# The means of the latents' squares: one f32 product replaced by two float32r products of halves

## The edit

The sums of squares are split: ScalarE copies a sum into float32r (`squares_hi`), VectorE subtracts this from the sum (`squares_lo`), and TensorE sums the two halves over the partitions with two float32r products into one bank. The halves lie in place of the squares (`sq_half` is the same memory as `sq`, typed float32r; `to_halves` only holds the space ahead of it). The matrix of equal entries becomes float32r as well, rounded by a copy on GpSimd. `squares_hi` stands in ScalarE's queue behind splits and evictions, and `squares_lo` in VectorE's behind the sums.

```diff
--- before.py
+++ after.py
@@ -91,7 +91,8 @@
         self.ident = sb("ident", [P, P], F32)
         self.ident16 = sb("ident16", [P, P], BF16)
         self.mask = sb("mask", [P, P], BF16)
-        self.mean_mat = sb("mean_mat", [P, P], F32)
+        self.mean_r = sb("mean_mat", [P, P], F32R)
+        self.mean_mat = self.mean_r[:].bitcast(F32)
         self.eps = sb("eps", [P, 1], F32)
         self.prm_t = sb("prm_t", [P, R_END], F32)
         self.taps_t = sb("taps_t", [P, KT * TAPS], F32)
@@ -166,6 +167,10 @@
     MEAN_BANK = [4, 5, 6, 7, 6, 7, 2, 3]
     KEY = PRE - 1
     KHALF = 2 * TC
+    with ExitStack() as qctx:
+        sb = lambda n, s, d: qctx.enter_context(nc.sbuf_tensor(n, s, d))
+        sb("to_halves", [P, KT * GCOLS + 4 * KT * P + PAD + S], F32)
+        sq_half = sb("sq_halves", [P, S], F32R)[:].rearrange("p (i t n) -> p i t n", i=2, t=LT)
     with ExitStack() as ctx:
         sb = lambda n, s, d: ctx.enter_context(nc.sbuf_tensor(n, s, d))
         sems = []
@@ -588,6 +593,10 @@
                         act.wait_ge(scaled, n - 1)
                     act.activation(sq[:, n % 2], lat[:, :, chunk(c)], ACT.Square).then_inc(squared, 1)
 
+                def squares_hi(n):
+                    act.wait_ge(summed, n + 1)
+                    act.activation(sq_half[:, n % 2, 1, :], sq[:, n % 2, 0, :], ACT.Copy).then_inc(sums_done, 1)
+
                 def root(n):
 
                     act.wait_ge(mean_mm, n + 1)
@@ -629,6 +638,8 @@
                         if c < 2:
                             square(c)
                 split_hi(2)
+                squares_hi(0)
+                squares_hi(1)
                 evict(0, NC_ - 1)
                 evict(1, NC_ - 1)
                 split_hi(3)
@@ -649,10 +660,14 @@
                     hi_of(c)
                     act.wait_ge(part_lo_done, c + 1)
                     evict(2, c)
+                    if c < 2:
+                        squares_hi(c + 2)
                 for c in range(NC_):
                     evict(3, c)
                     if c < 2:
                         square(NC_ + c)
+                squares_hi(NC_)
+                squares_hi(NC_ + 1)
                 split_hi(5)
                 for h in range(2):
                     act.wait_ge(chunk_mm, mm_no(KEY, 2 * h + 1))
@@ -721,8 +736,9 @@
                             act.wait_ge(part_hi_out, 16 * NC_)
                             act.wait_ge(part_lo_out, 16 * NC_)
                             act.activation(kr_hi, ang[0:ROPE, :], ACT.Copy).then_inc(kr_split, 1)
-                            hi_of(NC_)
-                            hi_of(NC_ + 1)
+                            for n in (NC_, NC_ + 1):
+                                hi_of(n)
+                                squares_hi(n + 2)
                         if tile == TAIL + 2 and c == 0:
                             ln_roots()
                         if (tile, c) == (LAST - 1, NC_ - 1):
@@ -801,14 +817,16 @@
             def _(pool):
                 pool.memset(k.ident[:], 0.0).then_inc(consts, 1)
                 pool.memset(k.mask[:], 0.0).then_inc(consts, 1)
-                pool.memset(k.mean_mat[:], 1.0 / D).then_inc(consts, 1)
+                mean_entry = k.taps_t[:, 0:P]
+                pool.memset(mean_entry, 1.0 / D).then_inc(consts, 1)
                 pool.memset(k.eps[:], EPS).then_inc(consts, 1)
                 pool.wait_ge(consts, 4)
                 pool.affine_select(out=k.ident[:], in_=k.ident[:], compare_op=ALU.not_equal, fill=1.0, base=0,
                                    pattern=[[-1, P]], channel_multiplier=1).then_inc(consts, 1)
                 pool.affine_select(out=k.mask[:], in_=k.mask[:], compare_op=ALU.is_ge, fill=NEG, base=0,
                                    pattern=[[-1, P]], channel_multiplier=1).then_inc(consts, 1)
-                pool.wait_ge(consts, 6)
+                pool.tensor_copy(k.mean_r[:], mean_entry).then_inc(consts, 1)
+                pool.wait_ge(consts, 7)
                 pool.tensor_copy(k.ident16[:], k.ident[:]).then_inc(consts, 1)
                 pool.memset(halfpi[:], TWO_PI / 4).then_inc(filled, 1)
                 pool.memset(u[:, 0:PAD], 0.0).then_inc(filled, 1)
@@ -943,8 +961,15 @@
                     dve.tensor_tensor(sq[:, n % 2, 0, :], sq[:, n % 2, 0, :], sq[:, n % 2, 1, :],
                                       ALU.add).then_inc(summed, 1)
 
-                sum_squares(0)
-                sum_squares(1)
+                def squares_lo(n):
+                    dve.wait_ge(sums_done, TT + n + 1)
+                    dve.tensor_tensor(sq_half[:, n % 2, 0, :], sq[:, n % 2, 0, :], sq_half[:, n % 2, 1, :].bitcast(F32),
+                                      ALU.subtract).then_inc(h_lo_done, 1)
+
+                for n in range(2):
+                    sum_squares(n)
+                for n in range(2):
+                    squares_lo(n)
                 def normalise(n):
 
                     a, c = divmod(n, NC_)
@@ -976,9 +1001,12 @@
                             dve.wait_ge(angle_step, n)
                         angle().then_inc(angle_step, 1)
 
-                for c in range(2):
-                    normalise(c)
-                    sum_squares(c + 2)
+                normalise(0)
+                sum_squares(2)
+                normalise(1)
+                squares_lo(2)
+                sum_squares(3)
+                squares_lo(3)
                 angles()
                 for c in range(2, NC_):
                     normalise(c)
@@ -999,6 +1027,8 @@
                 gate_piece(0)
                 sum_squares(NC_)
                 sum_squares(NC_ + 1)
+                squares_lo(NC_)
+                squares_lo(NC_ + 1)
 
                 dve.wait_ge(trig_out, 16)
                 dve.wait_ge(gate_step, KT)
@@ -1019,8 +1049,10 @@
                 dve.wait_ge(kr_split, 1)
                 dve.tensor_tensor(ang[0:ROPE, :], ang[0:ROPE, :], kr_hi.bitcast(F32), ALU.subtract).then_inc(kr_split, 1)
                 sum_squares(NC_ + 2)
+                squares_lo(NC_ + 2)
                 normalise(NC_ + 1)
                 sum_squares(NC_ + 3)
+                squares_lo(NC_ + 3)
                 for n in (NC_ + 2, NC_ + 3):
                     normalise(n)
                 dve.wait_ge(kr_out, 32)
@@ -1196,7 +1228,7 @@
                         mm = pe.transpose(ps[:, b, j * P:(j + 1) * P], at, k.ident[:])
                     mm.then_inc(x_turned, 1)
 
-                pe.wait_ge(consts, 6)
+                pe.wait_ge(consts, 7)
                 pe.wait_ge(c_in, 16)
                 pe.transpose(ps_par[:, C_COL:C_COL + KT], prm[R_C:R_C + KT, :],
                              k.ident[0:KT, 0:KT]).then_inc(c_turned, 1)
@@ -1231,14 +1263,15 @@
 
                 def mean_of(n):
                     b = MEAN_BANK[n]
-                    pe.wait_ge(summed, n + 1)
+                    pe.wait_ge(h_lo_done, N_PIECE + n + 1)
                     if n < NC_:
                         pe.wait_ge(chunk_out, out_no(1, n))
                     elif n < NC_ + 2:
                         pe.wait_ge(chunk_out, out_no(3, b - NC_))
                     else:
                         pe.wait_ge(kpe_step, 2)
-                    pe.matmul(ps[:, b, :], k.mean_mat[:], sq[:, n % 2, 0, :], start=True, stop=True).then_inc(mean_mm, 1)
+                    pe.matmul(ps[:, b, :], k.mean_r[:], sq_half[:, n % 2, 1, :], start=True, stop=False)
+                    pe.matmul(ps[:, b, :], k.mean_r[:], sq_half[:, n % 2, 0, :], start=False, stop=True).then_inc(mean_mm, 1)
 
                 MEANS = {(2, 0): (0, 1), (3, 0): (2,), (3, 1): (3,), (5, 0): (4, 5), (6, 0): (6,), (6, 1): (7,)}
                 ROOTS = {(3, c): c + 1 for c in range(NC_)}
```

## The computation

```python
def rms_norm(x, w):
    xf = x.astype(jnp.float32)
    y = xf * lax.rsqrt(jnp.mean(xf * xf, axis=-1, keepdims=True) + EPS)
    return (y * w.astype(jnp.float32)).astype(x.dtype)

h = rms_norm(x, norm_w[l]) * (1.0 + scale[:, None, :]) + shift[:, None, :]   # 2048 x 1024
proj = h @ w_in[l]
a_val, a_glu, a_gate, cq, ckv, k_pe, b_gate, g_a, g_b = jnp.split(proj, split_points, axis=-1)
...
q = (rms_norm(cq, q_norm_w[l]) @ w_uq[l])      # cq: 2048 x 256
kv = (rms_norm(ckv, kv_norm_w[l]) @ w_ukv[l])  # ckv: 2048 x 256
...   # convolution branch, causal attention over 8 heads, gates, output projections, final norm
```

## Where the time went without the edit

| | |
|---|---|
| time, median of 3 runs | 2596.09 us (2595.48 to 2596.93) |
| the profiled execution | 2595.87 us, span 2594.0 us |
| TensorE busy | 2535.4 us, 98% |
| VectorE busy | 1709.9 us, 66% |
| ScalarE busy | 875.0 us, 34% |
| GpSimd busy | 689.2 us, 27% |
| granted clock of TensorE, mean | 0.998 |

### One profiled run, no edit

How to read it: one execution, slowest core, us unless ns; L and a number is a source line. 1 busy time by engine, 2 the same in 40 slices (tenths; PEclk the granted TensorE clock), 3 DMA queues, 4 the chain that set the end, 5 groups by cost and what they waited for, 6 DMA issues and landing times. The chain is left out here.

```text
span 2594.0 us, 30760 instructions
## 1 busy us (share of the span) xinstructions
PE 2535.4 (98%) x12058; PEld 2092.6 (81%) x12058; DVE 1709.9 (66%) x2025; ACT 875.0 (34%) x1735; POOL 689.2 (27%) x621
## 2 busy tenths in 40 slices
PE   5999999999999999999999999999999999999998
PEld 4788888888888888788878888888888788888887
DVE  5678787989889898657466676676677522223343
ACT  3552111111111111133455655655656521111221
POOL 2223111111111111133133333333344310323422
PEclk9999999999999999999999999999999999999999
DMA  8023321313213121179824214214213264757532
GB/s 310 25 94 122 91 57 58 91 49 90 57 58 90 49 83 57 62 242 305 297 100 143 82 68 139 82 68 138 82 69 103 84 229 138 224 203 234 188 138 81
DMA packets 193180, 316.48 MB, mean 122 GB/s; under 512 B 14249, under 2 KB 107501, under 8 KB 182412
## 3 DMA queue, kind: packets, MB, share of 16 engines
q1 hardware_dynamic: 183164, 289.08, 34.2%
q0 software_dynamic: 5120, 16.78, 2.0%
q10 hardware_dynamic: 4752, 8.65, 0.9%
HBM read 207.52 MB, written 106.95 MB: 121 GB/s over the span
## 5 line engine op out<-in xcount | busy, mean ns | idle before, releaser
L52 PE MATMUL ps_proj<-h_hi,w_hi 128*128 128x512 f32 x1664 | 655.5, 394 | 9.2 <-DVE h_lo L937 6.8
L54 PE MATMUL ps_proj<-h_hi,w_lo 128*128 128x512 f32 x1664 | 648.8, 390 | 0.0
L53 PE MATMUL ps_proj<-h_lo,w_hi 128*128 128x512 f32 x1664 | 648.7, 390 | 0.0
L1046 DVE SCALAR_TENSOR_TENSOR acc<-u,taps_t,acc 128x2048 f32<-128x2048 f32 x240 | 628.9, 2621 | 8.5
L829 POOL TENSOR_TENSOR w_lo<-raw,w_hi 128x1024 fp32r<-128x1024 f32 x52 | 175.0, 3365 | 808.2 <-ACT w_hi L558 808.2
L52 PEld LDWEIGHTS ps_proj<-h_hi,w_hi 128*128 128x128 f32 x1664 | 312.9, 188 | 77.1 <-issue 7.5
L54 PEld LDWEIGHTS ps_proj<-h_hi,w_lo 128*128 128x128 f32 x1664 | 313.0, 188 | 65.6
L53 PEld LDWEIGHTS ps_proj<-h_lo,w_hi 128*128 128x128 f32 x1664 | 313.2, 188 | 65.3 <-issue 1.9
L2033 POOL TENSOR_SCALAR prob<-prob,rinv 128x512 f32<-128x512 f32 (+2 forms) x320 | 199.8, 642 | 348.3 <-DVE rinv L1916 345.3
L1977 DVE TENSOR_TENSOR pt_lo<-ps_t,pt_hi 128x512 fp32r<-128x512 f32 (+1 forms) x320 | 192.7, 607 | 76.6 <-ACT pt_hi L1894 72.8
L1960 DVE TENSOR_REDUCE nmax<-ps_ring 128x1 f32<-128x512 f32 (+3 forms) x288 | 176.2, 622 | 95.0 <-PE ps_ring L1760 77.0
(11 more groups left out here) (272 smaller groups left out, 4044.4 us busy)
## 6 DMA issues: line engine op xcount, KB each, us to landing
qlat<-qlat_dram SPq DMA_DIRECT2D x32, 1024.0 KB, 7.6
raw<-in_w_in_dram SPq DMA_DIRECT2D x52, 512.0 KB, 6.4
under_h<-in_w_ada_dram SPq DMA_DIRECT2D x8, 1024.0 KB, 10.7
ga_dram<-lat SPq DMA_DIRECT2D x8, 1024.0 KB, 5.0
gb_dram<-lat SPq DMA_DIRECT2D x8, 1024.0 KB, 5.2
agate_dram<-lat SPq DMA_DIRECT2D x8, 1024.0 KB, 5.0
conv_dram<-acc SPq DMA_DIRECT2D x8, 1024.0 KB, 3.9
v_dram<-v_st SPq DMA_DIRECT2D x4, 2048.0 KB, 8.9
```

Source lines behind the costliest of these rows:

```text
L52: pe.matmul(out, wh, xh, start=first, stop=False)
L53: pe.matmul(out, wh, xl, start=False, stop=False)
L54: return pe.matmul(out, wl, xh, start=False, stop=last)
L1046: dve.scalar_tensor_tensor(acc[:], u[:, n:n + S], tap(n), acc[:], ALU.mult, ALU.add).then_inc(conv_tap if n < TAPS - 1 else conv_done, 1)
```

## Timing with the edit

Change in run time: +0.18%.

The changed kernel takes 2601.18 us, the median of 14 runs (2598.42 to 2603.04), against 2596.16 us of the kernel before in 14 runs on the same chip: a ratio of 1.0018, 95% interval 1.0011 to 1.0026. That is 5.0 us or 0.19% slower, clear of the noise. The profiled execution took 2602.21 us.

A forecast was written before the change was run, and what follows sets the result against it. TensorE was taken to set the time, its inputs arriving just before need. Its 3.2 us gain was outweighed by later operands, about +2.3 us net after mean 7 and not given back: 2598.2 us, range 2594.5 to 2601.5.

The forecast's parts named there:

- a fall of the clock: If TensorE's clock falls in the new gaps, some 3 us come on top of the forecast time.
- two nets: TensorE's forecast net delays: about +1.2 us after means 4 and 5, about +2.3 us after mean 7.
- The gain of the products: On TensorE, two new-type products replace two f32 passes: 0.40 us saved a mean, 3.2 us for all eight.
- Means 0 and 1: Their added ScalarE and VectorE work was to fit in, since TensorE waits there for a weight anyway.
- The weight of tile 5: GpSimd's low half of it moves some 2.6 us to 177.9, so TensorE waits before means 4 and 5.
- the term for means 6 and 7: Tile 6: mean 7's halves ready near 208.5 us, TensorE there at 206.6; net about +2.3 us after mean 7.
- The float32r matrix with its copy: Rival in the experiments: time is lost in the head, before any mean; about 2598.2 us; no chance given.
- The amount of added work: Rival in the experiments: extra ScalarE and VectorE work costs wherever it stands; 2599.5 us with six means split; no chance given.

## Review

### Why the range held and the sum fell short

The main cause of the slower time is that TensorE waits ahead of the means of the squares in its seventh tile (tile 6), 1.45 us for mean 6 and 3.61 us for mean 7, and then runs eight products at half its clock. With these two means put back to one f32 product each the kernel took 2595.84 us, and with these two alone split 2602.91 us, against 2596.52 us before and 2601.18 us for the whole change. The waits come from VectorE's subtractions for the low halves, which GpSimd held up (2.4 us each in place of 0.69): with GpSimd's subtraction of the latent cut to one column, and nothing moved, the kernel took 2596.15 us, and 1.81 us of the two waits were left.

**The forecast as a whole.** It was no change worth the name: 2598.2 us, 2.1 us above before, with a range from 2594.5 to 2601.5. The kernel is 5.0 us slower (ratio 1.0018, 1.0011 to 1.0026). The time lies in the range and, by its middle, just within the 0.2%; the side was right, the size not. That the range held owes something to luck: 2601.18 us lies 0.3 us inside its end. The sum with the 3 us that the forecast set on a fall of the clock, 2601.2, meets the measured time by chance, since that fall cost 1.6 us in the kernel's trace, and the errors went both ways: too much was counted at means 4 and 5, too little at 6 and 7. The forecast's two nets are also not quite what its terms give: 177.9 less 176.17, less two gains of 0.40, is +0.9 us and not +1.2 after mean 5, and 208.5 less 206.03, less 0.40, is +2.1 and not +2.3 after mean 7. That decides nothing.

**The gain of the products was right.** Forecast were 0.40 us a mean, from 1.02 to 0.62 us. At means 2 and 3, where nothing waits, the first product with the low half of `h` (L53) behind the mean shows it: the shift against before falls from 1.96 us, behind means 0 and 1, to 1.58 (139.19 to 140.77) and 1.18 (145.53 to 146.71), by 0.38 and 0.40 us. The two products are 0.24 us apart.

**Means 0 and 1 did not fit in free of cost.** The forecast took their added work as free, since TensorE waits there for a weight anyway, and let them keep their gain of 0.8 us. The changed kernel's trace is 2.05 us late at the end of tile 1, ahead of every mean (113.89 to 115.94), and 1.96 us late behind these two (116.53 to 118.49), so 0.09 us was gained. VectorE's two subtractions there took 3.08 us together and not 1.38, again beside GpSimd, which was at a weight's low half from 114.08 until 116.48; mean 0 began at 117.13, 0.65 us after that weight was ready.

**The weight of tile 5 was late, by less than forecast.** The later angles and two more copies on ScalarE were to move GpSimd's low half of that weight by 2.6 us; counted from the end of tile 1 it moved by 1.7 (172.86 to 176.61, less 2.05). GpSimd waits for a store before that, 4.15 us in place of 4.97, and this took up part of the delay. Behind means 4 and 5 the kernel stood at +0.12 us (178.11 to 180.28, less 2.05), where +1.2 was forecast. So the six means up to there gained nothing: their 2.4 us went into waits of 2.3 us ahead of means 0 and 4.

**The step that failed was the term for means 6 and 7.** It took VectorE's subtraction as 0.69 us, the time of a sum of the same size, and so had the two halves for mean 7 ready near 208.5 us. The order was foreseen: VectorE, with the reciprocal behind, waited 2.6 us for ScalarE's high half for mean 6, which stands behind a wait for a store. But each subtraction took 2.4 us, since it met GpSimd's subtraction of 2.4 us and ended some 0.55 us after it. Two such terms are 3.5 us too much; the halves of mean 7 were ready at 213.16, or 211.6 without the 1.55 us by which VectorE was late at the sum of mean 6 already (196.05 to 197.60), which is 3.1 us after 208.5. With GpSimd's subtraction cut to one column both took 0.69 us, mean 7 waited 1.81 us, as forecast (1.9), and the kernel stood 1.3 us behind the one before at that place, where the forecast had 2.3 since it had counted too much at means 4 and 5; in the changed kernel it was 5.4. The Trainium skill, "SBUF — State Buffer", section "Who interferes with whom", says that a VectorE instruction with two SBUF inputs contends with a GpSimd instruction that reads SBUF, and that what the two share is an exclusive lock. This case's trace agrees: 2.45 us beside GpSimd, 0.69 us without. The trace of before had shown it too: the sum of squares took 0.69 us alone, but 2.04 us at 123.34, while GpSimd ran from 122.44 to 124.84:

```profile
122.44 2.40 POOL L838 TENSOR_TENSOR part<-lat,part 128x1024 fp32r<-128x1024 f32 x1 [4.12 <-ACT part L609]
...
123.34 2.04 DVE L943 TENSOR_TENSOR acc<-acc 128x512 f32<-128x512 f32 x1 [2.08 <-ACT acc L589]
```

**The fall of the clock was named, and left out of the sum.** The forecast set some 3 us on it, with no row behind the figure. In the changed kernel's trace the granted clock over the 4 us from 212 us on was 0.67, and eight products were 0.43 us apart, 1.6 us in all; in the trace with these two means alone split 14 products took 6.1 us from the first start to the one behind them (214.31 to 220.45), 2.9 us more than at 0.23 apart. The clock fell in both traces in which the wait ahead of mean 7 was 3.6 us. After every wait of 2.0 us and less ahead of a mean it stayed at the upper of its two levels, 2.4 GHz.

**The rivals fell.** The float32r matrix with its copy, alone, took 2596.64 us against 2596.52. The amount of added work is not it either: with all of it in place, but ScalarE's two high halves moved ahead of its wait for the store, the kernel took 2594.42 us, 2.1 us less than the kernel before (ratio 0.9983 to 1.0000).

**What stays open.** In the profiled pair, counted from the end of tile 1, the products behind mean 7 are 5.36 us later, and 6.4 us once the clock is back (208.50 to 216.96, less 2.05), while the medians differ by 5.0 us. Traces spread by more than that rest: the end of tile 1 stood between 113.78 and 116.59 us in the seven. Nor does the whole shift there, 8.5 us, last: counted product by product it still stands at 1160 us, and by 2100 us 2.1 us of it are gone; the spans differ by 6.3 us. The five other traces come nearer to that of the kernel before by 1.2 to 3.3 us in that stretch too, so that trace was itself slow there, for a cause that was not looked for. How often the clock falls behind mean 7 was seen in the profiled runs alone.

### What to carry to other kernels

A cheaper product can buy nothing if its operands must be made by two more engines in turn (here each of the eight means was 0.40 us cheaper on TensorE, and the kernel 5.0 us slower): count the chain up to the product, at every place where it stands, and not the product. For a VectorE instruction with two inputs in SBUF, the on-chip memory, look up in the trace what GpSimd does at that moment, and take its duration from a row that met GpSimd as well as from one that did not (here 2.4 and 0.69 us). Put a new instruction ahead of the waits in its engine's queue that it does not need.

### What was not expected of the hardware

The clock does not fall behind every wait of the same length. Much later in the front phase TensorE waits 2.2 us for ScalarE in every one of the seven traces. Over the stretch from 1100 to 1150 us the granted clock was 0.97 in five of them and 1.00 in two; in the trace of before eight products there start 0.43 us apart (1102.26 to 1105.24). The stretch in the changed kernel (TensorE's busy time and instructions, granted clock, DMA share, GB/s):

```profile
1100.00:1150.00 50.00, 47.79 (x197) 0.97 0.55 183
```

and in the one with GpSimd's subtraction cut to one column:

```profile
1100.00:1150.00 50.00, 47.79 (x204) 1.00 0.65 213
```

The same holds for the head. Just before 80 us TensorE waits 2.3 us in the kernel before, 2.5 us in the changed kernel and 2.3 us in the one with the float32r matrix alone; the granted clock from 80 to 90 us was 1.00, 0.83 and 0.84. The stretch in the changed kernel, by the same columns:

```profile
80.00:90.00 10.00, 10.00 (x46) 0.83 0.01 2
```

Between the first and the second group of four transposes in that stretch (80.75 and 82.57 in the kernel before, 82.04 and 84.65 in the changed one) the shift grew from 1.29 to 2.08 us. Such falls move the products behind them by 1 to 2 us in a trace, a good part of what the change costs, so that two traces are best compared from a mark shortly ahead of the place in question.
